# Expert weights in blocks of 1,792 columns, nine slots, hidden blocks turned on VectorE

## What was changed

Each expert is done in two steps of 1,792 columns. The gate and the up weight of a step come in four blocks of 256 rows each, in runs of 7 KB, and the down weight in four blocks with one run of 14 KB on each partition; before, runs were 4 KB (2 KB in an expert's fourth step) and 16 KB. The room of the eight slots is cut into nine slots of 14 KB on each partition, and a slot is free again as soon as the matmuls of its two row chunks are done. A tile of 32 tokens gets a PSUM bank of its own, with the four quarters of 448 columns in the four column quarters of the array. The hidden block stays in that layout: VectorE turns it in blocks of 32 x 32, and the transposes on TensorE with their copies on ScalarE go. The down product of a step runs after gate and up of the next.

The core of the diff (the counterparts for the small tiles of gathering and scattering are left out):

```diff
-HOMES = (0, 1, 2, 3, None, None, 4, 5)
+WIDE = 1792
+QUARTER = WIDE // 4
+ROWS_OF = WIDE // P
+WIDE_SLOT = 2 * WIDE
+WIDE_SLOTS = 9
...
-    per = D_EXP // 512
-    steps = [{"m": m, "groups": list(range(per * m + g, per * m + min(g + 2, per)))}
-             for m in range(EXPERTS) for g in range(0, per, 2)]
+    steps = [{"m": m, "s": s} for m in range(EXPERTS) for s in range(D_EXP // WIDE)]
     downs = {}
 
     def columns_in(q, key, name):
 
-        m, now = steps[q]["m"], steps[q]["groups"]
-        c0, deep = 512 * (now[0] % per), KD // len(now)
-        steps[q][key] = [block((name, m, slice(k, k + deep), slice(c0, c0 + 512 * len(now))), P, deep, 512 * len(now))
-                         for k in range(0, KD, deep)]
-
-    def lower(i):
-
-        m, g = divmod(i, per)
-        deep = 2 if i == EXPERTS * per - 1 else 4
-        downs[i] = [block(("moe_w_down_2", m, slice(k, k + deep), slice(0, D)), P, deep, D)
-                    for k in range(4 * g, 4 * g + 4, deep)]
+        m, s = steps[q]["m"], steps[q]["s"]
+        steps[q][key] = [block((name, m, slice(k, k + 2), slice(WIDE * s, WIDE * s + WIDE)), P, 2, WIDE)
+                         for k in range(0, KD, 2)]
+
+    def lower(q):
+
+        m, s = steps[q]["m"], steps[q]["s"]
+        downs[q] = [block(("moe_w_down_2", m, s, j), P, 1, WIDE_SLOT) for j in range(4)]
 
     first_slot = len(blocks)
-    for q in range(len(steps) + 1):
-        late = steps[q - 1]["groups"] if q else []
-        if q < len(steps):
-            columns_in(q, "gate", "moe_w_gate_2")
-            columns_in(q, "up", "moe_w_up_2")
-        for i in late:
-            lower(i)
+    for q in range(len(steps)):
+        columns_in(q, "gate", "moe_w_gate_2")
+        columns_in(q, "up", "moe_w_up_2")
+        if q:
+            lower(q - 1)
+    lower(len(steps) - 1)
...
+        room_of = sb("slots", [P, (SLOTS + LATE) * SLOT])
+        slots = room_of[:, 0:SLOTS * SLOT].rearrange("p (i c) -> p i c", i=SLOTS)
+        late = room_of[:, SLOTS * SLOT:(SLOTS + LATE) * SLOT]
...
-        hidden = flat[:, 0:1024].rearrange("p (b s) -> p b s", b=2)
-        gated = flat[:, 1024:2048].rearrange("p (b s) -> p b s", b=2)
+        gated = flat[:, 0:3 * QUARTER].rearrange("p (c n) -> p c n", c=3)
...
+        turned_room = [PT[:, :, :, :, :].rearrange("p a j k n -> p (a j k n)")[:, 672 * i:672 * i + 672] for i in range(3)]
+        turned_room.append(flat[:, 3 * QUARTER:3 * QUARTER + 672])
...
+        wide_homes = sorted(range(WIDE_SLOTS), key=freed_at)
...
+            return wide_homes[(n - first_slot) % WIDE_SLOTS]
...
+            home = room_of[:, WIDE_SLOT * i:WIDE_SLOT * (i + 1)] if wide else slots[:, i]
...
-            return [g for g in range(1, EXPERTS // 2 + 1) if turns_of_expert * (2 * g - 1) - 2 == q]
+            return [g for g in range(1, EXPERTS // 2 + 1) if turns_of_expert * (2 * g - 1) - 1 == q]
...
-                        g, k0 = divmod(ks.start, 4)
-                        src = w.rearrange("e (g p k) c -> p (e g) k c", p=P, k=4)[:, g, k0:k0 + ks.stop - ks.start, cs]
+                        src = w.rearrange("e (s p k) c -> p (e s) (k c)", p=P, k=ROWS_OF)[
+                            :, ks:ks + 1, WIDE_SLOT * cs:WIDE_SLOT * cs + WIDE_SLOT]
...
+                if first_slot + WIDE_SLOTS <= n:
+                    sp.wait_ge(*lane.of(("used", n - WIDE_SLOTS)))
+                elif first_slot <= n:
+                    for old in over_old(slot_at(n)):
+                        if old < SLOTS:
+                            sp.wait_ge(*lane.of(("used", first_slot - SLOTS + (old - first_slot) % SLOTS)))
+                    if over_old(slot_at(n))[-1] >= SLOTS:
+                        sp.wait_ge(*lane.of(("used", memory_read)))
+                        sp.wait_ge(*lane.of(("turned", odd, len(stages[odd][1]["units"]) - 1, 1)))
+                        sp.wait_ge(*lane.of(("normed", odd, len(stages[odd][1]["sets"]) - 1)))
...
+            def wide_columns(q, w, rings):
+
+                m, tiles = steps_of[q]["m"], TILES[steps_of[q]["m"]]
+                x = xs[side(m) % 2][:, :, columns_of(m)]
+                banks = wide_bank[w, q] = [(r, *bank(lane, r)) for r in rings[0:tiles]]
+                for j, block_n in enumerate(steps_of[q][w]):
+                    v = slot(block_n)
+                    for k in (2 * j, 2 * j + 1):
+                        for c, (r, b, n) in enumerate(banks):
+                            if k == 0:
+                                pe.wait_ge(*emptied(lane, r, n))
+                            for i in range(4):
+                                last = pe.matmul(b[TILE * i:TILE * i + TILE, 0:QUARTER], x[:, k, TILE * c:TILE * c + TILE],
+                                                 v[:, k % 2, QUARTER * i:QUARTER * i + QUARTER], start=(k == 0),
+                                                 stop=(k == KD - 1))
+                            read = [("used", block_n)] if k % 2 and c == tiles - 1 else []
+                            if k == KD - 1:
+                                last.then_inc(*lane.tick(filled[r], ("full", r, n), *read))
+                            elif read:
+                                last.then_inc(*lane.tick(down_done, *read))
+
+            def wide_down(q, downs):
+
+                m, s = steps_of[q]["m"], steps_of[q]["s"]
+                if s == 0:
+                    sums_bank[m] = [bank(lane, "x") for _ in range(TILES[m] - 1)]
+                    for _, n in sums_bank[m]:
+                        pe.wait_ge(*emptied(lane, "x", n))
+                turned = turned_of(q)
+                pe.wait_ge(*lane.of(("wide_turned", q)))
+                products = []
+                if TILES[m] == 3:
+                    for row in range(0, ROWS_OF, 2):
+                        for o in range(2):
+                            products += [(0, j, c, row + o, half) for j, (c, half) in enumerate(((0, 0), (1, 0), (2, 0), (2, 1)))]
+                        products += [(1, j, c, row + o, 1) for j, (c, o) in enumerate(((0, 0), (1, 0), (0, 1), (1, 1)))]
+                else:
+                    for row in range(ROWS_OF):
+                        products += [(0, j, c, row, half) for j, (c, half) in enumerate(((0, 0), (1, 0), (0, 1), (1, 1)))]
+                home = [(2 * row + half) // 7 for _, _, _, row, half in products]
+                finals = {max(i for i, p in enumerate(products) if p[0] == a): a for a in range(TILES[m] - 1)}
+                for i, (a, j, c, row, half) in enumerate(products):
+                    b, n = sums_bank[m][a]
+                    if home[i] not in home[:i]:
+                        slot(downs[q][home[i]])
+                    at = 512 * ((2 * row + half) % 7)
+                    before = [p for p in products[:i] if p[0:2] == (a, j)]
+                    behind = [p for p in products[i + 1:] if p[0:2] == (a, j)]
+                    last = pe.matmul(b[TILE * j:TILE * j + TILE, :], turned[row // 7][:, row % 7, TILE * c:TILE * c + TILE],
+                                     slot_view(downs[q][home[i]])[:, 0, at:at + 512], start=(s == 0 and not before),
+                                     stop=(s == turns_of_expert - 1 and not behind))
+                    read = [] if home[i] in home[i + 1:] else [("used", downs[q][home[i]])]
+                    read += [("wide_down", q)] if i == len(products) - 1 else []
+                    if s == turns_of_expert - 1 and i in finals:
+                        last.then_inc(*lane.tick(x_full, ("full", "x", n), *read))
+                    elif read:
+                        last.then_inc(*lane.tick(down_done, *read))
...
-                def tiles(q, r, parts, release):
-
-                    m, one = steps[q]["m"], len(steps[q]["groups"]) == 1
-                    deep = KD if one else KD // 2
-                    x = xs[side(m) % 2][:, :, columns_of(m)]
-                    b, n = bank(lane, r)
-                    pe.wait_ge(*emptied(lane, r, n))
-                    for k in range(KD):
-                        if k % deep == 0:
-                            views = {w: slot(steps[q][w][k // deep]) for w, _, _ in parts}
-                        for j, (w, h, c) in enumerate(parts):
-                            last = pe.matmul(b[TILE * j:TILE * j + TILE, :], x[:, k, TILE * c:TILE * c + TILE],
-                                             views[w][:, k % deep, 512 * h:512 * h + 512], start=(k == 0), stop=(k == KD - 1))
-                        if k == deep - 1 < KD - 1 and release:
-                            last.then_inc(*lane.tick(down_done, *[("used", steps[q][w][0]) for w in release]))
-                    last.then_inc(*lane.tick(filled[r], ("full", r, n), *[("used", steps[q][w][-1]) for w in release]))
...
-                def turn_hidden(q, half):
-
-                    pe.wait_ge(*lane.of((("hid_a", "hid_b")[half], q)))
-                    b, n = bank(lane, "a")
-                    pe.wait_ge(*emptied(lane, "a", n))
```

(157 more changed lines are left out.)

98 lines of the change are left out of this document (7 added, 91 removed).

## The computation

```python
N_EXPERTS = 8
TOP_K = 2
D_FF_EXPERT = 3584
...
def moe_swiglu(x, w_router, w_gate, w_up, w_down):
    logits = (x @ w_router).astype(jnp.float32)
    top_val, top_idx = lax.top_k(logits, TOP_K)
    top_w = jax.nn.softmax(top_val, axis=-1)
    gate = jnp.einsum('bsk,bske->bse', top_w,
                      jax.nn.one_hot(top_idx, N_EXPERTS, dtype=jnp.float32)).astype(x.dtype)
    y = jnp.zeros_like(x)
    for e in range(N_EXPERTS):
        h = jax.nn.silu(x @ w_gate[e]) * (x @ w_up[e])
        y = y + gate[..., e:e + 1] * (h @ w_down[e])
    return y
```

## Baseline

| | us |
|---|---|
| time, median of 3 runs | 2275.15 |
| lowest and highest run | 2270.38, 2275.35 |
| time of the profiled execution | 2271.75 |
| its span | 2270.0 |
| PE busy over the span | 2193.4 (97%) |
| DVE busy over the span | 782.7 (34%) |
| ACT busy over the span | 370.2 (16%) |

### One profiled run, no edit

How to read it: one execution, slowest core, us unless ns; L and a number is a source line. 1 busy time by engine, 2 the same in 40 slices (tenths; PEclk the granted TensorE clock), 3 DMA queues, 4 the chain that set the end, 5 groups by cost and what they waited for, 6 DMA issues and landing times. The chain is left out here.

```text
span 2270.0 us, 35234 instructions
## 1 busy us (share of the span) xinstructions
PE 2193.4 (97%) x15079; PEld 1325.3 (58%) x15079; DVE 782.7 (34%) x1734; ACT 370.2 (16%) x950; POOL 109.1 (5%) x187
## 2 busy tenths in 40 slices
PE   8999999999999999999999999999999999989996
PEld 5879964879984766799557775333333233323332
DVE  3346763444783532367532524101110011101012
ACT  1421001241000251200012622100110011000000
POOL 3221000010000020100000200000000000000000
PEclk9999999999999999999998998999999999999998
DMA  9625244874336273342537262999999999999995
GB/s 315 228 84 184 75 172 176 167 229 149 128 118 235 68 255 130 104 167 94 191 111 266 64 232 108 370 362 413 414 411 414 411 413 410 414 411 413 408 415 224
DMA packets 174566, 564.53 MB, mean 249 GB/s; under 512 B 8808, under 2 KB 24360, under 8 KB 167112
## 3 DMA queue, kind: packets, MB, share of 16 engines
q1 hardware_dynamic: 164952, 536.92, 62.8%
q0 software_dynamic: 9456, 25.31, 3.9%
HBM read 554.60 MB, written 7.60 MB: 248 GB/s over the span
## 5 line engine op out<-in xcount | busy, mean ns | idle before, releaser
L2828 DVE TENSOR_TENSOR proj<-proj,ps_d 64x512 f32<-64x512 f32 (+2 forms) x32 | 22.1, 689 | 550.1 <-PE ps_d L1607 301.6
L1607 PE MATMUL ps_d<-slots,N 128*32 128x512 f32 x1440 | 180.4, 593 | 6.3 <-DMA slots<-in_moe_w_up 2.8
L1607 PE MATMUL ps_d<-slots,hT 128*32 128x512 f32 x1344 | 166.9, 595 | 8.4 <-DMA late<-in_moe_w_up 7.8
L1123 PE MATMUL ps_a<-hT,slots 128*128 128x256 f32 (+1 forms) x768 | 144.0, 349 | 1.9 <-ACT hT L1897 1.5
L1123 PEld LDWEIGHTS ps_a<-hT,slots 128*128 128x128 f32 x768 | 127.2, 193 | 19.0 <-issue 5.6
L1607 PEld LDWEIGHTS ps_d<-slots,N 128*32 128x32 f32 x1440 | 50.9, 110 | 112.3 <-issue 107.7
L1607 PEld LDWEIGHTS ps_d<-slots,hT 128*32 128x32 f32 x1344 | 47.1, 110 | 109.0 <-issue 107.1
L1098 PE MATMUL ps_a<-slots,hT 128*128 128x512 f32 (+4 forms) x288 | 101.5, 511 | 2.4 <-ACT hT L1897 2.4
L2116 ACT ACTIVATE PT<-ps_a 128x512 f32<-128x512 f32 x44 | 25.1, 596 | 411.2 <-PE ps_a L1699 411.0
L1655 PE MATMUL ps_x<-slots,PT 128*32 128x512 f32 x672 | 88.4, 593 | 0.0
L1676 PE MATMUL ps_x<-slots,PT 128*32 128x512 f32 x672 | 78.4, 611 | 4.4 <-DMA slots<-in_moe_w_down 4.3
(11 more groups left out here) (496 smaller groups left out, 3529.7 us busy)
## 6 DMA issues: line engine op xcount, KB each, us to landing
slots<-in_moe_w_gate SPq DMA_DIRECT2D x42, 2048.0 KB, 21.8
slots<-in_moe_w_up SPq DMA_DIRECT2D x42, 2048.0 KB, 21.9
slots<-in_moe_w_down SPq DMA_DIRECT2D x41, 2048.0 KB, 18.9
slots<-in_ffn_w_gate_up SPq DMA_DIRECT2D x20, 2048.0 KB, 10.4
late<-in_moe_w_gate SPq DMA_DIRECT2D x14, 2048.0 KB, 19.7
late<-in_moe_w_up SPq DMA_DIRECT2D x14, 2048.0 KB, 23.4
late<-in_moe_w_down SPq DMA_DIRECT2D x14, 2048.0 KB, 19.9
slots<-in_ffn_w_down SPq DMA_DIRECT2D x10, 2048.0 KB, 7.8
```

The source lines that it names most:

```text
L1123: last = pe.matmul(b[:, f * S + tokens.start:f * S + tokens.stop], v[:, k, part["c"] + P * f:part["c"] + P * f + P], lhs[:, k, tokens], st ...
L1607: last = pe.matmul(b[TILE * j:TILE * j + TILE, :], x[:, k, TILE * c:TILE * c + TILE], views[w][:, k % deep, 512 * h:512 * h + 512], start= ...
L2828: post(dve.tensor_tensor(hidden[low:high, half, :], gated[low:high, half, :], b[low:high, :], ALU.mult), *marks, *([("free", r, n)] if m = ...
```

## Measured

Run time went down by 1.2%.

The kernel after the change takes 2247.68 us (median of 4 runs, 2242.69 to 2252.57) beside 2275.25 us before (4 runs), a ratio of 0.9884 with a 95% interval of 0.9852 to 0.9915. The profiled execution has a span of 2240.9 us, 29.1 less than before. The four times lie in two pairs, 2242.69 and 2243.38 us at a mean granted clock of 0.991, and 2251.98 and 2252.57 at 0.986, so the median lies where no run did.

What follows compares the result with a forecast made beforehand. The prediction took the DMA transfers to bound the expert stage's steady part. Its terms: 2275 - 21 (rate) - 13 (start) - 2 (transposes) + 2 (last block), about 2240 us, range 2216 to 2266.

Steps and rivals of the forecast that it cites:

- Both gains of the forecast: Expert stage: 21 us from a faster transfer rate, and 13 us from fewer stretches without loads at its start.
- the transfers bound the stage: Expert stage, steady part: DMA share 1.02 at 413 GB/s, so time follows transfer rate and standstills; 352.3 MB either way.
- larger packets raise the rate: Expert stage: runs of 7 and 14 KB lift 413 GB/s to 424; 336 MB take 792 us instead of 813.
- a stretch of 5 us at 440 GB/s: Profile stretch with packets of 6.4 KB on average, down weights among them; upper end for the 424 GB/s estimate.
- slots which come free one by one: Start of expert stage: a block comes free about every 4.5 us, recovering 13 of 20 us lost in gaps.
- three gaps in the loads: Nothing loaded from 1400 to 1410 us, later stretches at 243 and 160 GB/s: 10, 4 and 6 us against 413.
- TensorE's lost transposes: Expert stage: 26.2 us in 750 leave TensorE, mattering only where a "many" expert makes it the later engine; 2 us gained.
- the longer last block: End of the expert stage: the last block is longer after the change, costing about 2 us.
- The way to the other side: "Many" experts: TensorE in 448-column quarters, a weight load each, falls behind; transfers stand still, about 2295 us; slower: chance 0.08.

## Looking back

### Why the prediction was right, and which term was not

The prediction was 2240 us in a range of 2216 to 2266; the time is 2247.68. The main cause of the gain is the length of the runs: they raised the steady rate of the transfers from 412 to 421 GB/s. With gate and up cut into runs of 3.5 KB and everything else left as the change has it, the rate fell to 411 and the kernel took 2262.0 us, 17.3 more than a control that loads the same pieces in runs of 7 KB (14.6 more in the expert stage). Both gains of the forecast were real and both were put too high, so the time came out 8 us above its centre.

- That the transfers bound the stage, so that the time follows their rate: right for all but its start. From 1600 to 2200 us the DMA share is 1.01 or more before, after and in every experiment. With as many transposes as the change took away put back on TensorE as idle work, TensorE was busy for 12.2 us more of these 600, and the transfers still moved 421 GB/s.
- That larger packets raise the rate, to an estimated 424 GB/s, for 21 us: the mechanism was right, the term too large by about 4 us. Four kernels that differ in their runs put the time for 1 MB in these 600 us on a line, 2.373 us with 123 packets in it (after), 2.428 with 213 (before), 2.431 with 224 (runs of 3.5 KB) and 2.539 with 404 (1.75 KB); 421 GB/s is where the change lies on it. The estimate leaned on a stretch of 5 us at 440 GB/s, in which long and short packets mix, and the line reaches only 435 with no packets at all: a window of a few microseconds should not have been one end of the interpolation. Nor does the gain apply to all of the 336 MB. In the first hundred microseconds TensorE holds up the loads, and 33 MB came in with runs of 3.5 KB as with 7 KB; 303 x (2.428 - 2.373) = 17 us is left.
- That slots which come free one by one give 13 us at the start: this is the step that failed. The 13 us were taken from three gaps in the loads, which were put down to slots that are handed back late and in pairs. Against the steady rates, loading from the first matmul on lost 24.9 us before and 16.6 after, so the whole start, with the transposes' share in it, gained 8.3 us. The release gave about 3.6 of them: with the slots freed two at a time and nothing else changed, the stage took 3.6 us longer, and the median did not rise (2247.45 us). That is not the release of the kernel before, but its first load comes nearly as late, 9.3 us after the first matmul, beside 10.6 before and 4.8 after. A block did come free every 4.5 us, as forecast (loads were issued at 1400.9, 1405.4 and 1409.9 us). For the most part the gaps are there because TensorE, in the first expert with its three tiles, has not read the blocks yet: it read an estimated 354 GB/s before and 382 after, less than the 412 and 421 that the transfers can bring, and so a gap is left after the change too (268 GB/s from 1460 to 1470 us).
- That TensorE's lost transposes are worth 2 us: near. Put back, they cost 3.0 us of the stage, nearly all of it in the first expert, which took 101.3 us instead of 98.4. The ones put back were lighter (22.3 us of TensorE in all) than those of the kernel before (30.0), so the true worth may be somewhat more.
- That the longer last block costs 2 us: hardly seen. The loads thin out over 12 us at their end instead of 7.5, an estimated 1.4 us of loss, but the span then ends 22.4 us after the last load instead of 23.0. No run measured it alone.
- The way to the other side, TensorE falling behind the loads in quarters of 448 columns, to 2295 us: it did not come. From 1600 to 2200 us the transfers never stand still, and TensorE is busy for 567.88 us beside 579.52 before.

The terms nearly add up. Counted from its first matmul, the stage became 25.2 us shorter: by the traces about 17 us from the rate and 8.3 from the start, less some 0.8 at the end. By the experiments, cutting the runs to 3.5 KB gave back 14.6 us, freeing in pairs 3.6 and the transposes 3.0, together 21.2. With all three undone in one kernel the stage lost 23.0, and the time was 2269.8 us beside 2270.53 of the kernel before (ratio 0.9997, 0.9984 to 1.0009). What is left, 2.2 us of the stage, is about what single executions scatter, and its cause stays open.

The Trainium skill, in "DMA: Bandwidth & Descriptors", section "Where 436 GB/s comes from", gives 435 GB/s as the ceiling of the ports into SBUF for one core. The 435 GB/s that the line of the four kernels reaches with no packets agrees. The same page of the Trainium skill, section "Measured", which has transfers issued from GpSimd, asks for at least 1 MiB in each for 75% of the peak. Here, with transfers issued by SyncE and many in flight (one lands 30 us after its issue, where its bytes alone take 4.4 us), gate and up in pieces of 0.92 MB and of 1.84 MB gave the same 421 GB/s, 97% of that ceiling; the length of the runs inside them counted, and their size did not.

### What to carry to other kernels

Where a stage streams weights and the DMA share is 1, count the packets for each MB first, and take the rates for the estimate from windows of some hundred microseconds, never from a few. Work taken off an engine that is not the bound is worth only the stretch in which it is: here, of 22 us of transposes put back on TensorE, 3 showed, nearly all in the first expert. Find that stretch before the gain is counted. A gap in the transfers while slots are full is first a question of how fast the reader reads (here 354 GB/s, where the transfers could bring 412), and only then of how finely it gives the slots back.

### What the runs showed of the hardware

- A packet cost the 16 DMA engines 0.59 ns beside its bytes, or 16 x 0.59 = 9.4 ns on one engine, and that held from 123 to 404 packets for each MB (2.373 to 2.539 us for it). Runs of 4 KB are still on the slope: at the 412 GB/s before, 213 packets of 0.59 ns for each MB are 0.126 us of 2.428, or 5% of the time.
- The expert stage began at the full clock in some runs and at the lower level in others. Its first 16 records took 1.71 us in the kernel after, and 3.21 us in the kernel with the transposes put back, where the granted clock from 1390 to 1400 us was 0.50, the lower level of 1.2 GHz, beside 0.75 after the change; in both TensorE had waited 2.34 us for VectorE's normalisation some 14 us before. Why the clock came back earlier in one than in the other, no run shows. The first expert took 1492.2 - 1396.1 = 96.1 us after the change and 98.4 with two transfers for each block and a start at the lower clock, about as much of a difference as the smaller terms that were to be measured.
